# Expert weights split by whole tiles in four-deep rings, with the activations' parts issued first

**Profiler page.** The page is one execution under the profiler, slowest core; times in us unless marked ns, Lnnn a source line. Parts: engine busy times, 40 slices in busy tenths (PEclk is TensorE's granted clock), DMA queues, the critical chain, the costliest instruction groups (busy, mean ns, idle before and its releaser), DMA issues.

```text
span 2066.2 us, 43340 instructions
## 1 busy us (share of the span) xinstructions
PE 2001.3 (97%) x12616; PEld 1792.2 (87%) x12616; DVE 1488.5 (72%) x3743; ACT 1054.0 (51%) x2059; POOL 27.7 (1%) x56
## 2 busy tenths in 40 slices
PE   5989999999999999999999899999999999999997
PEld 4847899999999877777779689999999998888886
DVE  5663778877777688888875348886777767777776
ACT  2032245755555555555554423566555555555554
POOL 0000000000000000000000000000000000000000
PEclk7999999999999999999989999999999999999999
DMA  9861279865556899999830324877565677777774
GB/s 377 333 234 42 101 272 288 254 192 174 171 176 177 269 329 327 317 333 321 279 106 31 153 106 125 228 219 214 176 174 170 176 207 244 240 241 241 241 241 152
DMA packets 170903, 446.77 MB, mean 216 GB/s; under 512 B 19024, under 2 KB 85840, under 8 KB 166880
## 3 DMA queue, kind: packets, MB, share of 16 engines
q1 hardware_dynamic: 163472, 392.65, 60.0%
q0 software_dynamic: 7376, 53.45, 6.7%
HBM read 409.32 MB, written 36.70 MB: 216 GB/s over the span
## 4 chain that ended last, share of the span: by engine, by line
PE 94%; ACT 2%; DVE 2%; DMA 1%; issue 1%; DVEq 0%; ACTq 0%; SPq 0%
PE bank L492 93%; ACT big L913 1%; DMA big<-in_w_mod 1%; PE bank L626 1%; DVE raw L1079 0%; DVE big L1174 0%; DVE big L1096 0%; DVE wmod_ring L1096 0%; DVE x_lo L1088 0%; ACT hi L871 0%; ACT L973 0%; ACT big L931 0%; DMA cst<-in_consts 0%; PE bank L803 0%; ACT raw L860 0%
## 5 line engine op out<-in xcount | busy, mean ns | idle before, releaser
L1338 DVE TENSOR_TENSOR lo<-raw,hi 128x512 fp32r<-128x512 f32 x1024 | 702.8, 690 | 346.6 <-ACT hi L967 342.3
L967 ACT ACTIVATE hi<-raw 128x512 fp32r<-128x512 f32 x1024 | 642.6, 629 | 445.3 <-PE bank L492 433.2
L492 PE MATMUL bank<-x_hi,hi 128*128 128x256 f32 x2152 | 623.1, 290 | 3.6 <-ACT work L973 1.6
L492 PE MATMUL bank<-x_hi,lo 128*128 128x256 f32 x2152 | 610.7, 284 | 0.0
L492 PE MATMUL bank<-x_lo,hi 128*128 128x256 f32 x2152 | 606.2, 283 | 0.0
L492 PEld LDWEIGHTS bank<-x_hi,hi 128*128 128x128 f32 x2152 | 414.1, 192 | 6.4 <-issue 4.5
L492 PEld LDWEIGHTS bank<-x_hi,lo 128*128 128x128 f32 x2152 | 414.3, 193 | 0.0
L492 PEld LDWEIGHTS bank<-x_lo,hi 128*128 128x128 f32 x2152 | 411.8, 192 | 0.0
L492 PE MATMUL bank<-hi,a_hi 128*128 128x512 f32 x1024 | 401.1, 392 | 3.4 <-issue 2.1
L492 PE MATMUL bank<-hi,a_lo 128*128 128x512 f32 x1024 | 398.8, 389 | 0.0
L492 PE MATMUL bank<-lo,a_hi 128*128 128x512 f32 x1024 | 398.6, 389 | 0.0
(11 more groups left out here) (157 smaller groups left out, 1305.3 us busy)
## 6 DMA issues: line engine op xcount, KB each, us to landing
raw<-in_u SPq DMA_DIRECT2D x256, 512.0 KB, 3.9
raw<-in_v SPq DMA_DIRECT2D x256, 512.0 KB, 4.6
s_store<-work SPq DMA_DIRECT2D x256, 128.0 KB, 3.7
wmod_ring<-s_store SPq DMA_DIRECT2D x256, 128.0 KB, 3.7
wmod_ring<-in_w_mod SPq DMA_DIRECT2D x54, 512.0 KB, 5.8
big<-in_w_mod SPq DMA_DIRECT2D x40, 512.0 KB, 6.2
big<-in_w_q POOLq DMA_DIRECT2D x16, 1024.0 KB, 6.3
big<-in_w_in POOLq DMA_DIRECT2D x6, 2048.0 KB, 13.4
```

Of the source, the lines that this page charges most:

```text
L492: return nc.tensor.matmul(o, w, x, start=start, stop=stop, skip_group_check=free)
L967: f(hi[:, r % 2, c], raw[:, r, c], ACT.Copy).then_inc(s[l]["hi_done"], 1)
L1338: v.tensor_tensor(lo[:, r % 2, c], raw[:, r, c], hi[:, r % 2, c].bitcast(F32), ALU.subtract).then_inc(s[l]["lo_done"], 1)
```

**Starting point.**

- time, median of 3 runs: 2069.59 us (2067.72 to 2069.62)
- the profiled execution's own time: 2068.17 us
- its span: 2066.2 us
- TensorE matmuls (PE) busy: 2001.3 us (97%)
- VectorE (DVE) busy: 1488.5 us (72%)
- ScalarE (ACT) busy: 1054.0 us (51%)
- granted TensorE clock, mean: 0.981
- chain that ended last, by engine: PE 94%; ACT 2%; DVE 2%; DMA 1%; issue 1%

**Computes.**

```python
for l in range(2):
    mod = silu(c) @ w_mod[l] + b_mod[l]          # six vectors of 1024
    sh1, sc1, g1, sh2, sc2, g2 = split(mod, 6)
    h = rmsnorm(x, norm_mix[l]) * (1 + sc1) + sh1
    x = x + g1 * mixer(h, w_in[l], w_out[l])     # projection, attention, projection
    h = rmsnorm(x, norm_ffn[l]) * (1 + sc2) + sh2
    x = x + g2 * peer(h, w_q[l], sub_keys[l], u[l], v[l])
return rmsnorm(x, final_norm)

def peer(h, w_q, sub_keys, u, v):                # u, v: 16384 experts x 1024
    eidx, gates = ...                            # 8 heads x the top 16 experts, softmax gates
    a = gelu(u[eidx] @ h) * gates
    return sum(a * v[eidx])
```

**Patch.** The rings of `hi` and `lo` go from two tiles to four, and each tile is split in one instruction per engine in place of two halves. ScalarE splits three tiles ahead in place of two. In `down`, `split_a` and `lower_a` are issued ahead of the next weight tile's split and subtraction. In layer 1's projection the first three tiles are multiplied as plain float32 from the unsplit tiles, and the splits that stood ahead of the norm are gone. The first load of layer 0's projection weights is released in two parts. The memory for the larger rings comes in part from a smaller scratch area for dynamic DMAs.

```diff
-SPLITS = 2
+SPLITS = 4
+PLAIN_TILES = 3
...
+                        if n == 0:
+                            pool.wait_ge(s[0]["mod_tile"], 4)
+                            pool.dma_start(big[:, 0:2 * D], w[:, 0:2 * D]).then_inc(win_in[6], 16)
+                            pool.wait_ge(s[0]["mod_tile"], EARLY - 1)
+                            b = 2 * D
+                        if n == 1:
+                            pool.wait_ge(s[0]["mod_tile"], EARLY)
                         pool.dma_start(big[:, b:e], w[:, b:e]).then_inc(win_in[n], 16)
...
+                for m in range(PLAIN_TILES):
+                    weights_in(m)
+                    for k in range(KT):
+                        if m == 0:
+                            pe.wait_ge(norms["h_ready"], KT * 2 + k + 1)
+                        last = mm(bank[m][:, 0:T], w_qk(1, m, k), hT[:, k, :], k == 0, k == KT - 1)
+                    last.then_inc(s[1]["wt_used"], 1)
...
-                if l == 1:
-                    for w in range(2):
-                        for h in range(2):
-                            split_in(w, h)
                 norm(2 * l)
...
-                def split(n, r, h, round_, wait=True):
+                def split(n, r, round_, wait=True):
                     act.wait_ge(raw_in[r], 16 * (round_ + 1) + 16 * l * (STREAM // RAWS))
                     if wait:
-                        act.wait_ge(s[l]["w_used"], 2 * n + h - 3)
-                    c = slice(h * HALF, (h + 1) * HALF)
-                    f(hi[:, r % 2, c], raw[:, r, c], ACT.Copy).then_inc(s[l]["hi_done"], 1)
+                        act.wait_ge(s[l]["w_used"], n - 3)
+                    f(hi[:, r], raw[:, r], ACT.Copy).then_inc(s[l]["hi_done"], 1)
...
                 def split_a(j, r, b, wait=True):
                     act.wait_ge(s[l]["a_ready"], j + 1)
                     if wait:
-                        act.wait_ge(s[l]["w_used"], STREAM + 2 * j - 2)
+                        act.wait_ge(s[l]["w_used"], NKEY + j - 1)
                     f(a_hi[:, r % 2, :], back[:, b, :], ACT.Copy).then_inc(s[l]["ah_done"], 1)
...
-                def down_step(j, r, round_):
-                    nr, nround = (r + 2) % 4, round_ + (r + 2) // 4 + NKEY // 4
-                    for h in range(2):
-                        split(NKEY + 2 + j, nr, h, nround)
-                    split_a(j + 2, r, nr)
+                def down_step(j, a, r, round_):
+                    split_a(a, r, (r + 2) % 4)
+                    if j is not None:
+                        split(NKEY + 3 + j, (r + 3) % 4, round_ + (r + 3) // 4 + NKEY // 4)
...
-                def lower(n, r, h):
-                    dve.wait_ge(s[l]["hi_done"], 2 * n + h + 1)
-                    c = slice(h * HALF, (h + 1) * HALF)
-                    v.tensor_tensor(lo[:, r % 2, c], raw[:, r, c], hi[:, r % 2, c].bitcast(F32), ALU.subtract).then_inc(s[l]["lo_done"], 1)
+                def lower(n, r):
+                    dve.wait_ge(s[l]["hi_done"], n + 1)
+                    v.tensor_tensor(lo[:, r], raw[:, r], hi[:, r].bitcast(F32), ALU.subtract).then_inc(s[l]["lo_done"], 1)
...
+                lower(NKEY + 2, 2)
+
+                def down_step(j, r, round_, mods=None, left=True):
                     weigh(j + 2, (r + 2) % 4, round_ + (r + 2) // 4)
-                    for half in range(2):
-                        lower(NKEY + 2 + j, (r + 2) % 4, half)
                     lower_a(j + 2, r, (r + 2) % 4)
+                    if left:
+                        lower(NKEY + 3 + j, (r + 3) % 4)
                     if mods:
                         next_modulation(*mods)
```

More of the change, by code:

```diff
@@ L315, in build @@
             s[0][n] = sem(n)
-        for n in ("pl_done", "wh_done", "wl_done", "wt_used"):
+        for n in ("ph_done", "pl_done", "wh_done", "wl_done", "wt_used"):
             s[1][n] = sem(n)
@@ L388, in _ @@
                 for n in range(4, GROUP_AT):
-                    sp.wait_ge(s[l]["lo_done"], 2 * n - 6)
+                    sp.wait_ge(s[l]["lo_done"], n - 3)
                     load_u(n, n % 4)
@@ L398, in _ @@
                     for r in range(4):
-                        sp.wait_ge(s[l]["lo_done"], 8 * i + 2 * r - 6)
+                        sp.wait_ge(s[l]["lo_done"], 4 * i + r - 3)
                         load_u(4 * i + r, r)
@@ L416, in down_loads @@
                 def down_loads(j, i, r, fetches=True):
-                    sp.wait_ge(s[l]["lo_done"], STREAM - 6 + 2 * j)
+                    sp.wait_ge(s[l]["lo_done"], NKEY - 3 + j)
                     load_v(j, r)
@@ L439, in _ @@
                         down_loads(NKEY - 4 + r, NKEY // 4 - 1, r, r < 3)
-                sp.wait_ge(s[l]["lo_done"], 2 * STREAM)
+                sp.wait_ge(s[l]["lo_done"], STREAM)
                 sp.dma_start(raw[:, 0:2].rearrange("p a n -> p (a n)"), x_store).then_inc(x_back, 16)
@@ L476, in _ @@
                 else:
-                    pool.wait_ge(s[1]["wt_used"], 2 * WIN_TILES)
+                    pool.wait_ge(s[1]["wt_used"], WIN_TILES)
                 pool.dma_start(big[:, WOUT_AT:WOUT_AT + KT * D], a["w_out"][l]).then_inc(wout_in, 16)
@@ L508, in project_split, with weights_in @@
             def project_split():
-                def open_half(w, h):
-                    if h == 0 and w < QK_TILES[1] and w % 4 == 0:
+                def weights_in(w):
+                    if w < QK_TILES[1] and w % 4 == 0:
                         pe.wait_ge(win_in[w // 4], loads_in(1, min(4, QK_TILES[1] - w) * D))
-                    if h == 0 and w == QK_TILES[1]:
+                    if w == QK_TILES[1]:
                         pe.wait_ge(win_in[4], loads_in(1, KT * V_WIDTHS[1][0]))
-                    if h == 0 and w == WIN_TILES - 1:
+                    if w == WIN_TILES - 1:
                         pe.wait_ge(win_in[5], loads_in(1, KT * V_WIDTHS[1][1]))
-                    pe.wait_ge(s[1]["wh_done"], 2 * w + h + 1)
-                    pe.wait_ge(s[1]["wl_done"], 2 * w + h + 1)
+                    if w >= PLAIN_TILES:
+                        pe.wait_ge(s[1]["wh_done"], w - PLAIN_TILES + 1)
+                        pe.wait_ge(s[1]["wl_done"], w - PLAIN_TILES + 1)
                 def free_bank(u):
@@ new lines, in project_split @@
+                pe.wait_ge(s[1]["ph_done"], KT)
+                pe.wait_ge(s[1]["pl_done"], KT)
+                for m in range(PLAIN_TILES, QK_TILES[1]):
+                    weights_in(m)
+                    free_bank(m)
+                    o, r = bank[m % 4][:, 0:T], (m - PLAIN_TILES) % SPLITS
+                    for k in range(KT):
+                        c = slice(k * P, (k + 1) * P)
+                        mm(o, hi[:, r, c], x_hi[:, k, :], k == 0, False)
+                        mm(o, hi[:, r, c], x_lo[:, k, :], False, False)
+                        last = mm(o, lo[:, r, c], x_hi[:, k, :], False, k == KT - 1)
+                    last.then_inc(s[1]["wt_used"], 1)
@@ L554, in project_split @@
                     u = QK_TILES[1] + TT * part
+                    r = (w - PLAIN_TILES) % SPLITS
+                    weights_in(w)
                     if w in (QK_TILES[1], WIN_TILES - 1):
@@ L557, in project_split @@
                         free_bank(u + 1)
[L558 to L568, removed]
+                    for at in range(0, D, n):
+                        k = (w - QK_TILES[1]) * D // n + at // n if part == 0 else at // n
+                        c = slice(at, at + n)
+                        for t in range(TT):
+                            o, tok = bank[(u + t) % 4][:, 0:n], slice(t * P, (t + 1) * P)
+                            mm(o, x_hi[:, k, tok], hi[:, r, c], k == 0, False)
+                            mm(o, x_lo[:, k, tok], hi[:, r, c], False, False)
+                            last = mm(o, x_hi[:, k, tok], lo[:, r, c], False, k == KT - 1)
+                    last.then_inc(s[1]["wt_used"], 1)
             def project(l):
@@ L579, in project @@
                     if m < 0:
-                        pe.wait_ge(win_in[6], 16)
+                        pe.wait_ge(win_in[6], 32)
                         for k in range(KT):
@@ L584, in project @@
                     elif n < 0:
-                        if m % 4 == 0:
+                        if m % 4 == 0 and (l or m) or m == 2:
                             pe.wait_ge(win_in[m // 4], loads_in(l, min(4, QK_TILES[l] - m) * D))
@@ L735, in up @@
                         pe.wait_ge(s[l]["s_gelu"], n - 1)
[L736 to L745, removed]
+                    o = bank[4 + r % 2][:, 0:T]
+                    pe.wait_ge(s[l]["hi_done"], n + 1)
+                    pe.wait_ge(s[l]["lo_done"], n + 1)
+                    for k in range(KT):
+                        c = slice(k * P, (k + 1) * P)
+                        mm(o, hi[:, r, c], x_hi[:, k, :], k == 0, False)
+                        mm(o, hi[:, r, c], x_lo[:, k, :], False, False)
+                        last = mm(o, lo[:, r, c], x_hi[:, k, :], False, k == KT - 1)
```

(155 more changed lines are left out.)

31 lines of the change are left out of this document (1 added, 30 removed).

**Effect.** Slower: a run takes 5.6% more time than it did.

The changed kernel took 2185.6 us (median, 2183.74 to 2189.15) against 2068.91 us: 1.0565 times as long, 95% interval 1.055 to 1.058, so 117 us slower. Its profiled execution has a span of 2187.2 us, 121 us over the span before.

The account below looks back on a forecast made before the run. The prediction took a serial VectorE-ScalarE loop in `down`, about 3.3 us a tile against TensorE's 2.82, as the bound. It summed 2069.6 + 122 (loop) + 43 (modulations) - 6 (gains) to about 2228 us, range 2175 to 2275.

Parts of the forecast that it names:

- The loop: In `down`, each tile passes `weigh`, `split_a`, `split`, `lower` in series: about 3.3 us, costing 0.48 us x 126 steps x 2 layers.
- The estimates for the whole-tile instructions: In `down`, one whole-tile instruction was estimated at 1.05 us on ScalarE and 1.23 us on VectorE, from the half-tile times.
- The second handover: In `down`, the second wait between ScalarE and VectorE in each turn, taken as 0.1 us.
- TensorE's pace: In `down` of the kernel before, TensorE was said to set the pace at 2.82 us a tile.
- The modulation in the loop: In layer 0's `down`, a modulation and its copy, some 1.4 us, enter every fourth tile: 31 x 1.4, about 43 us more.
- The small gains: Earlier start 2 to 3 us, second projection about 2, expert-stage waits 2, partly lost to plain tiles; 6 us subtracted.
- The first projection: At the start, half the first weight load no longer precedes the modulation tiles waited for: 2 to 3 us gained.
- the second projection's norm: In layer 1's projection, the splits ahead of the norm go: about 2 us gained.
- The other side: In `down`, whole-tile instructions so cheap that the turn stays under 2.82 us; only gains remain, near 2063 us; faster 0.07.

**Why the prediction was right, and what it mis-sized.**

**The cause.** The prediction had the direction and the mechanism, and 2228 us where 2185.6 were measured. The change made VectorE and ScalarE wait for each other once per tile of `down`: the gate product of a tile on VectorE (`weigh`), its activation split on ScalarE (`split_a`), the next weight tile's split (`split`), that tile's subtraction on VectorE (`lower`), and then the next gate product. This loop takes 3.07 us a tile where TensorE needs 2.72, so the two `down` stages took 77.2 and 42.3 us longer. With the loop cut by moving one VectorE instruction (the next tile's gate product ahead of the subtraction), and all else as changed, the kernel took 2053.65 us in place of 2185.6, 15 us less than before the change. The order made the loop, and the whole-tile instructions made it long: the order alone, put into the kernel before, took 2105.53 us, and the changed kernel with half tiles in the loop 2099.3 us.

**The loop: right in kind, too long by 0.23 us.** The prediction put it at 3.3 us a tile; it measured 3.07. This is the term that was mis-sized most. (Its product, 0.48 x 126 x 2, is 121 us and not 122, which changes nothing.) The estimates for the whole-tile instructions held (1.05 and 1.23 us forecast, 1.047 and 1.222 measured), but the durations were laid end to end. `split` starts 0.33 us after `split_a`, which lasts 0.42, and the next `weigh` starts 1.14 us after `lower`, which lasts 1.23: consecutive instructions of one engine overlap by 0.09 us. The Trainium skill, ScalarE: Activation LUTs, section What ACT_TABLE_LOAD costs, states that "Back-to-back ACTIVATEs overlap by ≈ 93 ns". This trace agrees: 801.14 + 0.42 - 801.47 = 0.09. The second handover, from ScalarE to VectorE, took 0.03 and not 0.1 us.

**TensorE's pace: 2.82 us a tile was not its own.** In layer 1, where no modulation is summed, the kernel before took 348.35 / 128 = 2.72 us a tile, with the whole of `down` in one unbroken piece of the chain that ended last:

```profile
1430.67 618.06 PE bank L492 x3824
```

Layer 0's 360.25 us, from which the prediction read its 2.82, was 11.9 us longer. These are put down to the modulations, which layer 1 does not have, though that was not tried apart; with the gate product moved ahead in the changed kernel, layer 0 takes 348.35 us with all its modulations. In layer 1 the two slips partly cancel: 0.48 us a tile was forecast as the loss, 42.28 / 128 = 0.33 was measured. So 61 us were forecast there and 42 came.

**The modulation in the loop: right.** 31 x 1.4 = 43 us were forecast; layer 0's `down` took 437.40 - 390.63 = 46.8 us more than layer 1's, 1.51 for each of the 31 that stand in the loop (the 32nd comes after the last tile's parts). Layer 0 in all lost 77 us and not 61 + 43 = 104, for its loop too was 0.23 us a tile shorter than forecast: 29 us in 126 steps.

**The small gains: forecast 6 us, none left.** Outside `down` the changed kernel is 1.5 us slower. The first projection did start 2.5 us earlier (33.79 for 36.30 us), but at the start of layer 0's first expert stage only 0.3 were left (265.45 for 265.77 us, the same copy on ScalarE). Part of the rest went to TensorE's granted clock. It stood at 0.50, the 1.2 GHz level, until about 39.5 us in both kernels. So 14 matmuls of the projection ran at that level (33.79 to 39.40 us, 0.40 us each) where 8 did before; from 39.6 us on, at 2.4 GHz, a matmul took 0.21 us. Six more matmuls at the lower level are 1.2 of the 2.2 us that went. In the expert stage itself about 4 us were lost. A split now stands ahead of each gelu, and at the stage's start the fifth one waits for its load:

```profile
277.21 1.06 ACT L961 ACTIVATE hi<-raw 128x1024 fp32r<-128x1024 f32 x1 [4.22 <-DMA raw<-in_u]
278.17 0.36 ACT L967 ACTIVATE work<-bank 128x256 f32<-128x256 f32 x1
```

TensorE waited 2.4 us for that gelu, and not at all there before. Right after the wait the granted clock was 0.50, the 1.2 GHz level, from 278.5 to 281.8 us, where 15 matmuls ran; in the kernel before it stayed at 1.00 from 265 to 300 us. At the pace after it, 0.12 us a matmul, the 15 would have taken 1.8 us and not 3.3. The wait and the slow stretch together make up 3.9 us of the loss. From the end of layer 0's `down` to the start of layer 1's the gain was 2.5 us, about the size forecast for the second projection's norm.

**The other side.** The prediction's strongest rival, that whole-tile instructions would be so much cheaper that the loop stays under 2.82 us, did not come. In recorded durations they save about 0.16 us a tile on VectorE (1.222 us for two of 690 ns) and 0.21 on ScalarE, and less in elapsed time, since two halves in a row overlap (the pair took 1.29 us on VectorE and 1.14 on ScalarE). What they gave up is the overlap of the two engines within a tile, which the kernel with half tiles got back: 0.35 us a turn.

**What to carry to other kernels.**

When instructions of two in-order engines are reordered, follow the dependences once around, through each engine's program order too, and count how many tiles one turn spans. A turn of one tile is a floor for the stage, however deep the buffers are and however idle each engine looks; a turn of two tiles halves it. Larger instructions save busy time, but inside such a loop they add their whole length, so cut the loop first (here one instruction issued a tile ahead) and make the pieces larger after that.

**What the runs showed of the hardware.**

Two instructions of the same engine in a row overlapped by 0.09 us in the records on both ScalarE and VectorE; a handover took 0.10 us from VectorE to ScalarE (801.04 to 801.14) and 0.03 us back (802.51 to 802.54). TensorE's granted clock stayed at 1.00, the 2.4 GHz level, over `down` of layer 0 (mean from 703 to 1139 us) and of layer 1 (1779 to 2169.6 us), although in layer 0 the loop left its weight loads idle for about a third of the stretch, 277.39 us busy of 436. So the clock has no part in what `down` lost. At the start of layer 0's first expert stage it did fall, to 0.50 for some 3 us after TensorE had waited 2.4 us for a gelu.
